# Relevance products in three blocks, top-k rounds earlier, and one rotation spread over attention a, in a one-core decoder layer

## What was changed

The step list is reordered. The relevance products leave the projection halves and stand in three contiguous blocks of eight: behind the turn of ix, behind the rotation of qa, and behind the first half of ka. The order of the projections after ka is va, qb, kb in place of qb, kb, va. All 16 top-k rounds and the selection come before attention a, where two rounds and the selection stood between the halves of vb. The rotation of kb, of six GpSimd operations, is issued one operation at a time behind the scaling of the units 3 and on of attention a; it stood in one piece ahead of attention a. The operations and their number stay the same.

```diff
@@ front_steps
-    st += z("qa")[:1] + [("ix_back", 0, 0), ("rope", "ix", 0)] + turn("iq", NT) + turn("ix", 1)
-    st += z("qa")[1:] + rel(1) + [("rope", "qa", 0)]
+    st += z("qa")[:1] + [("ix_back", 0, 0), ("rope", "ix", 0)] + turn("iq", NT) + turn("ix", 1) + rel(1)
+    st += z("qa")[1:] + [("rope", "qa", 0)] + rel(2)
     rounds = [("topk", r, 0) for r in range(DSA_TOPK // 8)]
-    st += z("ka")[:1] + rel(2) + z("ka")[1:] + rel(3) + [("rope", "ka", 0)] + turn("qa", NT)
-    for n, w in enumerate(z("qb") + z("kb") + z("va")):
-        if w == ("z", "va", 1):
-            st += [("scores", "a", 0), ("scores", "a", 1)]
-        st += [w] + rounds[3 * n:min(3 * n + 3, BEFORE_A)]
+    st += z("ka")[:1] + rel(3) + z("ka")[1:] + rounds[:3] + [("rope", "ka", 0)] + turn("qa", NT)
+    for n, w in enumerate(z("va") + z("qb") + z("kb")):
+        if w == ("z", "kb", 1):
+            st += [("select", 0, 0), ("scores", "a", 0), ("scores", "a", 1)]
+        st += [w] + rounds[3 * n + 3:3 * n + 6]
         if n == 0:
             st += turn("ka", NT)
-        if w in (("z", "qb", 1), ("z", "kb", 1)):
-            st += [("rope", w[1], 0)]
+        if w == ("z", "qb", 1):
+            st += [("rope", "qb", 0)]
     st += [("scores", "a", 2)] + attention_steps("a", turn("qb", NT) + turn("kb", NT))
-    st += z("vb")[:1] + rounds[BEFORE_A:] + [("select", 0, 0), ("scores", "b", 0), ("scores", "b", 1)] + z("vb")[1:] + [("scores", "b", 2)]
+    st += z("vb")[:1] + [("scores", "b", 0), ("scores", "b", 1)] + z("vb")[1:] + [("scores", "b", 2)]
@@ place_banks
-                first = {"z": 4 * (s[1] in ("va", "vb")), ...
+                first = {"z": 4 * (s[1] in ("kb", "vb")), ...
@@ the pairs beside the projection halves (also taken out of the TensorE and ScalarE programs)
-BESIDE_Z = {s: {t: [("rel", n + 1, 2 * t), ("rel", n + 1, 2 * t + 1)] for t in range(NT)}
-            for n, s in enumerate((("z", "qa", 1), ("z", "ka", 0), ("z", "ka", 1)))}
-RELS = [s for s in FRONT if s[0] == "rel"]
@@ GpSimd
             for k, (xx, f) in enumerate(((x1, cos), (x2, sin), (x2, cos), (x1, sin))):
                 link(pool.tensor_tensor(part[k], xx, f, ALU.mult))
+                yield
             link(pool.tensor_tensor(x1, part[0], part[1], ALU.subtract))
+            yield
             link(pool.tensor_tensor(x2, part[2], part[3], ALU.add))
             pool.sem_inc(roped, 1)
+            yield
...
+        last_rope = iter(())
         for s in FRONT:
             if s[0] == "rope":
-                rope(s[1])
+                for _ in rope(s[1]):
+                    pass
+            if s == ("scores", "a", 1):
+                last_rope = rope("kb")
             if s[0] == "scores":
                 scale_rows(s[1], s[2])
+                if (s[1], s[2] >= LAG) == ("a", True):
+                    next(last_rope, None)
```

More of the change, by code:

```diff
@@ L93 @@
 LAG = 3
-BEFORE_A = DSA_TOPK // 8 - 2
 def unit(u):
@@ L170, in place_banks @@
             if s[2] == 0 and s[1] != "ix":
-                first = {"z": 4 * (s[1] in ("va", "vb")), "gate_a": 0, "gate_b": 0, "branch_a": 4, "branch_b": 4, "out": 4 * (s[1] == 1)}[kind]
+                first = {"z": 4 * (s[1] in ("kb", "vb")), "gate_a": 0, "gate_b": 0, "branch_a": 4, "branch_b": 4, "out": 4 * (s[1] == 1)}[kind]
                 for t in range(NT):
@@ L781, in front_step @@
                 if a != "ix":
-                    half_product(s, (act_hi, act_lo), 4 * i, (lambda t: beside_z(s, t)) if s in BESIDE_Z else None)
+                    half_product(s, (act_hi, act_lo), 4 * i)
                     return
@@ L869, in front_step @@
                     half_product(s, (act_hi, act_lo), 4 * i)
-        def beside_z(s, t):
-            for beside in BESIDE_Z[s][t]:
-                front_step(beside)
         def beside_gate(t):
@@ L880, in _ @@
         for s in FRONT:
-            if s not in sum(BESIDE_GATE.values(), []) + RELS:
+            if s not in sum(BESIDE_GATE.values(), []):
                 front_step(s)
@@ L1143, in step @@
                 if not last_half(s):
-                    for beside in sum(BESIDE_Z.get(s, {}).values(), []):
-                        step(beside)
                     return
@@ L1161, in step @@
                         act.copy(stage_z[:, STAGE[a], t, :], ps[:]).then_inc(bank_drained[b], 1)
-                    if s in BESIDE_Z:
-                        for beside in BESIDE_Z[s][t]:
-                            step(beside)
             elif kind == "ix_back":
@@ L1221, in _ @@
                 act.dma_start(xres, x[0].rearrange("(t p) d -> p t d", p=P)).then_inc(x_back, 16)
-            if s not in RELS:
-                step(s)
+            step(s)
             if s in (("turn", "h", 3), ("turn", "h", KD - 1)):
```

## The computation

```python
def hybrid_layer(x, ...):
    h = rms_norm(x, g_attn)
    z = jnp.matmul(h, w_in)                       # (512, 1024) @ (1024, 5704), float32
    qa, ka, va, qb, kb, vb, iq, ik, iw, ga, gb = jnp.split(z, offs, axis=-1)
    # rope (first 16 of the 64 columns of each head) on qa, ka, qb, kb, iq, ik
    o_a = moba_attention(qa, ka, va)              # 8 heads of 64, causal here
    o_b = dsa_attention(qb, kb, vb, iq, ik, iw)
    merged = sigmoid(ga) * (o_a @ w_br_a) + sigmoid(gb) * (o_b @ w_br_b)
    x = x + merged @ w_out
    x = x + hier_moe(rms_norm(x, g_ffn), ...)     # 32 experts, top 1 group, top 2 experts
    gate = jax.nn.sigmoid(jnp.matmul(rms_norm(x, g_ple), w_ple_gate))
    return x + gate * jnp.matmul(p_i, w_ple_proj)

def dsa_attention(q, k, v, iq, ik, iw):
    rel = einsum('bqhd,bsd->bhqs', iq, ik) * IDX_DIM ** -0.5
    score = einsum('bhqs,bqh->bqs', relu(rel), iw * IDX_HEADS ** -0.5)   # masked causally
    _, idx = lax.top_k(score, 128)                # the 128 keys that branch b may attend to
    ...
```

## Baseline

| | before |
|---|---|
| median of 3 runs (lowest to highest) | 1053.23 us (1051.08 to 1053.93) |
| the profiled execution: its time, its span | 1051.08 us, 1049.3 us |
| TensorE busy | 966.1 us, 92% |
| VectorE busy | 363.7 us, 35% |
| ScalarE busy | 304.6 us, 29% |
| GpSimd busy | 145.9 us, 14% |
| chain that ended last | TensorE 84%, VectorE 6%, DMA 4%, ScalarE 3%, GpSimd 2% |

### Profiler output for the unedited kernel

How to read it: one execution, slowest core, us unless ns; L and a number is a source line. 1 busy time by engine, 2 the same in 40 slices (tenths; PEclk the granted TensorE clock), 3 DMA queues, 4 the chain that set the end, 5 groups by cost and what they waited for, 6 DMA issues and landing times.

```text
span 1049.3 us, 11820 instructions
## 1 busy us (share of the span) xinstructions
PE 966.1 (92%) x4716; PEld 592.9 (57%) x4716; DVE 363.7 (35%) x761; ACT 304.6 (29%) x533; POOL 145.9 (14%) x143
## 2 busy tenths in 40 slices
PE   2999999999999999996999999999999989998496
PEld 2776788676688888784444444434433434343375
DVE  6234698555532424317121111111111111030764
ACT  5234333655532223223111111111111111211564
POOL 0022123745700000002000000000000000000300
PEclk9999999999999999998999999999999999999699
DMA  8331222000073250646899999999999999999401
GB/s 310 121 98 63 81 81 47 1 2 1 2 257 104 81 191 9 240 161 240 314 421 420 421 421 420 420 421 420 421 420 420 421 420 416 421 422 380 188 21 60
DMA packets 57479, 256.55 MB, mean 244 GB/s; under 512 B 11070, under 2 KB 11710, under 8 KB 32336
## 3 DMA queue, kind: packets, MB, share of 16 engines
q1 hardware_dynamic: 49600, 248.78, 59.4%
q0 software_dynamic: 2560, 4.20, 1.1%
q10 hardware_dynamic: 5264, 2.80, 1.0%
HBM read 249.47 MB, written 10.49 MB: 248 GB/s over the span
## 4 chain that ended last, share of the span: by engine, by line
PE 84%; DVE 6%; DMA 4%; ACT 3%; POOL 2%; issue 1%; ACTq 0%; POOLq 0%; DVEq 0%; SPq 0%
PE psum L685 36%; PE psum L982 11%; PE psum L998 10%; PE psum L983 9%; PE psum L944 6%; DMA slot<-in_w_up 3%; PE psum L963 2%; PE psum L953 2%; PE psum L1016 1%; DVE ht L1737 1%; PE psum L847 1%; PE psum L832 1%; PE psum L673 1%; PE psum L820 1%; PE psum L808 1%
## 5 line engine op out<-in xcount | busy, mean ns | idle before, releaser
L982 PE MATMUL psum<-slot,xt 128*64 128x512 f32 x512 | 227.7, 597 | 2.7 <-DMA slot<-in_w_up 2.1
L983 PE MATMUL psum<-slot,xt 128*64 128x512 f32 x512 | 227.7, 598 | 0.0
L685 PE MATMUL psum<-w_hi,act_hi 128*128 128x512 f32 x416 | 166.4, 400 | 3.7 <-DVE act_lo L1433 3.7
L685 PE MATMUL psum<-w_lo,act_hi 128*128 128x512 f32 x416 | 163.4, 393 | 0.0
L685 PE MATMUL psum<-w_hi,act_lo 128*128 128x512 f32 x416 | 163.4, 393 | 0.0
L998 PE MATMUL psum<-slot,ht 128*64 128x512 f32 x256 | 116.7, 598 | 16.5 <-DVE ht L1737 16.5
L1737 DVE COPY ht<-psum 128x256 f32<-128x256 f32 x32 | 13.6, 425 | 332.9 <-PE psum L963 332.9
L999 PE MATMUL psum<-slot,ht 128*64 128x512 f32 x256 | 116.7, 598 | 0.0
L982 PEld LDWEIGHTS psum<-slot,xt 128*64 128x64 f32 x512 | 68.9, 138 | 80.9 <-issue 79.0
L550 DVE TENSOR_TENSOR w_lo<-raw,w_hi 128x2048 fp32r<-128x2048 f32 (+1 forms) x31 | 70.7, 2285 | 119.1 <-ACT w_hi L545 119.1
L983 PEld LDWEIGHTS psum<-slot,xt 128*64 128x64 f32 x512 | 68.9, 138 | 61.7 <-issue 61.7
(11 more groups left out here) (263 smaller groups left out, 1264.8 us busy)
## 6 DMA issues: line engine op xcount, KB each, us to landing
slot<-in_w_gate SPq DMA_DIRECT2D x64, 1024.0 KB, 18.2
slot<-in_w_up SPq DMA_DIRECT2D x64, 1024.0 KB, 20.5
slot<-in_w_down SPq DMA_DIRECT2D x64, 1024.0 KB, 19.8
raw<-in_w_in SPq DMA_DIRECT2D x22, 1024.0 KB, 5.0
raw<-in_w_out SPq DMA_DIRECT2D x4, 1024.0 KB, 5.1
slot<-in_w_ple_gate SPq DMA_DIRECT2D x4, 1024.0 KB, 18.8
pair_in<-pair_rows SPq DMA_DIRECT2D x4, 1024.0 KB, 7.9
rows_tok<-in_x SPq DMA_DIRECT2D x4, 512.0 KB, 6.5
```

The source lines that it names most:

```text
L685: mms = [pe.matmul(ps, a, b, start=first and n == 0, stop=last and n == 2) for n, (a, b) in enumerate(ops)]
L982: mm_g = pe.matmul(ps[FIRST:2 * FIRST, :], left, g[:, k, :], start=first, stop=last)
L983: mm_u = pe.matmul(ps[0:FIRST, :], left, u[:, k, :], start=first, stop=last)
```

## Timing with the edit

Run time went up by 1.3%.

| | before | after |
|---|---|---|
| median (lowest to highest) | 1053.23 us (1051.08 to 1053.93) | 1066.78 us (1063.83 to 1067.92) |
| span of the profiled execution | 1049.3 us | 1062.7 us |
| TensorE busy | 966.1 us | 971.2 us |
| GpSimd busy | 145.9 us | 143.6 us |

The changed kernel is slower by 1.3%: the ratio is 1.013, with a 95% interval of 1.0113 to 1.0145. The forecast was 1060.5 us with a range up to 1066, so the direction was right and the size too small.

The account below looks back on a forecast made before the run. The prediction took TensorE to bound the rearranged stretch and summed 1053.2 + 5 (blocks) + 3 (rotation in attention a) - 0.7 (waits in attention b) = 1060.5 us, 8 in 10 between 1054 and 1066.

Parts of the forecast that it names:

- TensorE bounds the stretch: From 62 to 310 us TensorE was taken as the bound, its waits adding up to only about 5 us.
- the earlier top-k rounds gain nothing: Moving VectorE's top-k rounds earlier was said to take nothing off the path, with the matmul work unchanged.
- the blocks cost about 5 us: Three blocks of relevance products: about 5, 6 and 6.5 us, 17.5 in all against some 12.5 in pairs, adding about 5.
- the forecast's mechanism: In the blocks VectorE's accumulation sets the pace: 0.56 us at 256 columns, 0.85 at 512, about 1 beside qa's rotation.
- the spread rotation costs about 3 us: Attention a: six rotation steps of kb on GpSimd, perhaps 0.85 us each, 5 us, of which 2 are absorbed, adding 3.
- the slack that was to take up 2 us: Attention a: GpSimd's gaps of 0.45 and 0.64 us and the slack at the last units were to take 2 us.
- The gain from waits that disappear, 0.7 us: Attention b: waits that disappear were to save under 1 us, entered in the sum as 0.7 us.
- What was set against it: Not slower, about 1051 us: operand changes saved (12 times 0.2 us), accumulation and rotation hidden; 0.09 faster, 0.19 within 0.3%.

## Review

### Why the prediction had the direction right and the size wrong

**The main cause.** The changed kernel took 1066.78 us against 1053.23. In it the 24 relevance products stand in three contiguous blocks, and nothing fills TensorE while ScalarE empties the two banks that they go round. With the blocks alone put into the kernel before, it took 1061.16 us against 1052.06, and the stretch from the last turn of ix to the first turn of qa took 55.66 us as in the changed kernel, before 46.05. With four banks and four relu buffers, all else as changed, the stretch took 46.24 us: 7.9 us came back in the blocks and 1.5 in the weight matmuls behind block 1, which met the full clock again. So it isn't the contiguous order that costs 9.6 us but the order together with a queue of two. The other 3.9 us are the rotation of kb on GpSimd, spread over attention a.

**That TensorE bounds the stretch and that the earlier top-k rounds gain nothing: right.** The attention of branch b took 54.93 us after and 54.94 before, although two rounds and the selection had gone from ahead of it. From scores 2 of branch a to the first scores of b VectorE was busy for 25.3 us in place of 31.6, and TensorE gained nothing from it.

**That the blocks cost about 5 us: the step that failed, it was 9.6.** The forecast took VectorE's accumulation as the pace and counted 17.5 us for the blocks against 12.5 for the pairs. The blocks took 19.1 us and the pairs had cost 13.0, so this term is 6.2 us in place of 5. That it came so near is in part luck: one of the three blocks ran at VectorE's pace, and block 1 is about 1.2 us longer by something that the forecast didn't have. The larger part of what is missing was put at nothing: 1.1 us for a wait and 2.3 us of slower weight matmuls. One by one:

- The pace of blocks 1 and 3 was the round trip of a bank. TensorE may write a bank again only when its relu is done. In the trace after, this is the view of the chain that ended last (start, us):

```profile
90.19 0.85 PE psum L803 x3
91.07 0.50 ACT small L1171
91.59 0.63 DVE work L1430
92.27 0.04 issue
92.32 0.90 DVE work L1430
...
107.85 1.07 PE psum L803 x3
108.94 0.61 ACT small L1171
109.59 1.14 PE psum L803 x2
110.75 0.61 ACT small L1171
```

  In block 3, from 107.85 us, the chain alternates between product and relu, 1.81 us a round, and VectorE isn't in it. Only in block 2, where the rotation of qa runs on GpSimd at the same time, does it pass through VectorE's accumulations, 0.90 us each in place of the 0.62 us that one took in the kernel before while GpSimd stood still. With four relu buffers and two banks block 3 kept its 7.0 us and block 2 lost 0.9. So the forecast's mechanism holds beside a rotation only. It showed again when block 1 was moved behind the second half of qa, beside that rotation: there VectorE's accumulations were 0.86 us apart and the block took 5.6 us at full clock.
- The wait for ikt. The first product needs ScalarE's copy of the turned ix. Before, a tile of weight matmuls covered it; now TensorE stands for 0.87 us, 1.1 us between starts.
- The clock. At the third pair of block 1 TensorE's granted clock fell to half, after 7.25 us with 4.51 us of work, and the weight matmuls behind the block started 0.43 us apart until 80.9 us. That cost 1.7 us behind the block and, by comparison with the profile of the kernel with four relu buffers, whose clock stayed at 1.00 there, perhaps 1.2 us in it. The forecast had no term for it. The Trainium skill, "TensorE: Matmul & The Clock Gate", Part 1, says that the gate lets the engine run at 1.2 or 2.4 GHz by how busy it has been lately, and that the number of slow matmuls at the start of one and the same kernel differs from run to run. The two levels agree with the trace, 0.50 and 1.00 granted. Here the fall came in the middle of a kernel: five kernels with contiguous blocks were profiled besides, in one execution each, and four of them had a fall at block 1 and one had none.

**That the spread rotation costs about 3 us: right in kind, 0.9 us too small.** GpSimd does set the pace of attention a. With this part alone the stretch grew from 49.30 to 53.16 us and the kernel took 1056.28 us against 1052.06. The steps were sized well (0.73 us, 0.82 from start to start, 4.9 for six), but the slack that was to take up 2 us took 1.0. There was little slack, as the scalings of 512 columns were already late: before, TensorE's transposes waited for one of them once in attention a, for 0.34 us. In the changed kernel that wait is 0.82 us (at 208.90 us) and others that weren't there before stand beside it (start, us):

```profile
207.45 0.63 PE L827 MATMUL psum<-cst,raw 128*128 128x128 f32 x4 [0.29 <-POOL raw L1854]
208.90 0.65 PE L827 MATMUL psum<-cst,raw 128*128 128x128 f32 x4 [0.82 <-POOL raw L1854]
...
219.18 0.63 PE L827 MATMUL psum<-cst,raw 128*128 128x128 f32 x4 [0.56 <-POOL raw L1854]
```

**The gain from waits that disappear, 0.7 us: not there.** Attention b kept its 54.9 us. What was gained is 0.4 us elsewhere, from the first turn of qa to the scores of attention a.

**What was set against it,** that contiguous products save their changes of operand: there is a gain, but it was hidden. With four banks and four buffers the blocks cost 11.2 us in place of 13.0, 1.7 less; that it is the changes of operand wasn't shown apart. With two banks the waits outweigh it.

**Open.** Why the clock fell in block 1 and never in blocks 2 and 3, and why it stayed up in the one profile with four relu buffers, whose first products started at the same distances up to the point of the fall. About 3 us hang on it. The new order of va, qb and kb and the earlier top-k rounds weren't run alone; the two parts that were run cost 9.1 and 4.2 us of the 13.55 and leave next to nothing for them.

### What to carry to other kernels

Small products whose results another engine must fetch cost little between long runs of matmuls, and as a contiguous group they need a queue as deep as the round trip: here four banks in place of two brought the kernel from 1.3% to 0.4% above the old time, and four buffers besides took another 2.2 us off the stretch of the blocks. Before moving work to a helper engine inside a stage, look at that engine's idle time in the stage: with two gaps of half a microsecond between its operations, four fifths of what was added (3.9 of 4.9 us) came out at the end. And look at what work the moved steps covered, since a wait that the old profile doesn't show (ikt) appears when the cover goes.

### What the runs showed of the hardware

- TensorE's clock can be low in the middle of a kernel, not only at its start: in the changed kernel it was halved for about 7 us (74.0 to 80.9 us), from the middle of a block of 64-row products that waited for their banks. With such a block behind a full half of weight matmuls it was halved too (88 to 91 us); in the 4 us before that TensorE was busy for 1.46 and then 1.83 of 2.00 us. In one profile of a kernel with such a block, the one with four relu buffers, it stayed at 1.00.
- VectorE's accumulation over 384 columns took 0.62 us in the kernel before while GpSimd stood still (at 101.00 us) and 0.90 to 0.91 us in the changed kernel beside the rotation on GpSimd. The rotation's operation of 256 columns took 0.73 us in attention a and, in the kernel before, 1.03 us on average in the projection stage, where VectorE adds the products, splits weights and runs the top-k rounds.
